# Loads in halves, an FFN split ahead of its Silu, and side loads beside later slabs, in a two-layer block on 8 cores

## The chip, the cores and the metric

The kernel runs on 8 cores of one Trainium2 chip, each core with its own copy of the program and of the inputs. A core has a matrix engine (TensorE, PE in the trace, its weight loads PEld), VectorE (DVE), ScalarE (ACT), GpSimd (POOL) and SyncE (SP), here a queue that issues DMAs. The metric is the device time of the slowest core, in microseconds (us).

## The reference

Two transformer layers on 256 tokens of width 1024, in float32. What matters here:

```python
# first layer
h = rms_norm(x, norm1_gain); proj = h @ w_in        # 9216 columns
...
h2 = rms_norm(x, norm2_gain)
gate, up = split_cols(h2 @ w_ffn_in, (2816, 2816))
x = x + (jax.nn.silu(gate) * up) @ w_ffn_out
# second layer
hn = rms_norm_2(h, norm_mix)
(gq, gk, gv, gr, glr, nq, kc, vc, ks_, vs_, kw, vw, ng) = _split_cols(hn @ w_in_2)
o_gla = (rms_norm_2(o, out_norm).reshape(B, T, GLA_HEADS * GLA_DV) * silu(gr))
...
h = h + peer_ffn(rms_norm_2(h, norm_ffn), peer_wq, peer_subkeys, peer_down, peer_up)
```

## The kernel before

**Slabs.** The weights of the first layer, and a part of the second's, come as 88 slabs of 128 x 2048 floats (1 MB), through a ring of two (`ring`). To reach float32 accuracy on TensorE's faster number format, ScalarE copies a slab to its rounded high part (`split_hi`, L137, `wH`), and VectorE subtracts to get the low part (`split_lo`, L145, `wL`). TensorE then does three matmuls for each tile: high x high, high x low of the activations, low x high (`three`, L149 to L151), 48 matmuls of 256 columns a slab. `split_hi` of slab s waits until the slab has landed and until TensorE has used slab s - 2, whose place in `wH` it takes; `feed` on SyncE (L124) issues slab s once slab s - 2 is split. All engines run their own list in the written order and wait on semaphores.

**Front.** SyncE issues xT in two halves (L435), the gains (L436), slabs 0 and 1, x in two tiles (L439), the logits (L440), then slabs as they come free. ScalarE rounds xT times gain (L528, 8 instructions) and splits slab 0 in two halves (L531); VectorE makes the lows (L578, L593). TensorE runs 52 matmuls on the identity (`keep_warm`, L156) before `first_slab` (L499, L503), which takes slab 0 as all high-part matmuls of a column tile and then the low ones. After `split_hi` of slab 1, ScalarE waits for x and squares it (L536); GpSimd takes the root, VectorE builds two diagonals (L599), TensorE spreads the root over a row (L515) ahead of slab 2, and VectorE scales with it what it evicts (L584).

**FFN.** 22 slabs (from `s_in`), each with a gate tile and an up tile. For tile i VectorE evicts gate and up (L1496, L1497), ScalarE applies Silu (L1448), VectorE multiplies and splits (`finish_tile`). ScalarE's loop takes, for each slab after the first, `split_hi` of the next slab and then this slab's Silu; the first round has only the Silu. The gate of tile 0 waits for the root's row (L362), which TensorE makes in the middle of the second slab (L357). After slab `s_in + 2` SyncE issues twelve side loads in one go: `place`, `mem_in` (two tiles), `memT`, `subk` and eight gains (L1319 to L1326). From then on `after_slab` adds a slab of `w_own` beside every fourth slab, up to five.

**Second layer.** The last tile of the FFN is added, x is turned into psum banks (`last_norm`, a `RawNorm`), ScalarE and VectorE make its high and low (L331, L336), and TensorE takes the first slab (L1571 and what follows) with `three` for each k, waiting for the low of each pair. Later ScalarE does gelu, the gates' Sigmoid, a split, Silu of gr (L1771) and Exp (L1773); VectorE's product L1875 waits for the Exp, and TensorE's GLA scores (L1670) for the product. After about 680 us every core picks and gathers its experts (1 MB a token, 32 tokens).

Of the kernel before, what the change touches and what calls it, by code (L numbers as in the profile page):

```python
# [9 lines left out]
ALU = mybir.AluOpType  # L10
ACT = mybir.ActivationFunctionType
AX = mybir.AxisListType

P = 128
T = 256
# [62 lines left out]
def build(nc, ins, out):  # L78

    top = ExitStack()  # L80
    with top:
# [123 lines left out]
        dma_in, x_landed, first_hi, norm_lo = (sem(n) for n in ("dma_in", "x_landed", "first_slab_hi", "norm_lo"))  # L205
        x_scaled, root_spread = sem("x_scaled"), sem("root_spread")

# [223 lines left out]
        with nc.Block(no_gpsimd_drain=True) as block:  # L431
            @block.sync
            def _(sp):
                for i in range(2):
                    sp.dma_start(xT[:, 4 * i:4 * i + 4, :], ins["xT"][:, 4 * i:4 * i + 4, :]).then_inc(dma_in, 16)  # L435
                sp.dma_start(gains[:, :, :], ins["gains"]).then_inc(dma_in, 16)  # L436
                feed(sp, -1)
# [50 lines left out]
            def _(pe):  # L488
                def first_slab():
                    w = weights_of(0, KD)  # L490
                    for c in range(2):
                        cols_ = slice(c * P, (c + 1) * P)
                        for k in range(KD):
                            if c == 0 and k % 4 == 0:
                                pe.wait_ge(first_hi, KD + k // 4 + 1)
                            if c == 0:
                                pe.wait_ge(norm_lo, k + 1)
                            for half in range(2):
                                pe.matmul(psum[:, 0, c * T:(c + 1) * T], w[0][:, k, cols_], src_raw[half][:, k, :],  # L499
                                          start=(k == 0 and half == 0), stop=False)  # L500
                        pe.wait_ge(split_ready, 1)
                        for k in range(KD):
                            mm = pe.matmul(psum[:, 0, c * T:(c + 1) * T], w[1][:, k, cols_], rawH[:, k, :],  # L503
# [21 lines left out]
            def _(act):  # L525
                act.wait_ge(dma_in, 16 * 3)
                for k in range(KD):
                    act.activation(rawH[:, k, :], xT[:, k, :], ACT.Copy, scale=gains[:, 0, k:k + 1]).then_inc(first_hi, 1)  # L528
                act.wait_ge(slab_landed[0], 16)
                for i, half in enumerate(FIRST_HALF):  # L530
                    act.activation(wH[:, 0, half], ring[:, 0, half], ACT.Copy).then_inc(first_hi, 1)  # L531
# [7 lines left out]
                for s in range(1, N_WIN_TURNED):  # L539
# [1920 lines left out]
```

## Time and profile before

| | |
|---|---|
| median of 3 runs | 812.92 us (812.64 to 813.65) |
| profiled execution | 809.03 us |
| its span (slowest core, core 3) | 807.3 us |
| spans of the 8 cores | 795.7 to 807.3 us |
| busy on core 3: PE / PEld | 735.2 / 640.0 us |
| DVE / ACT / POOL | 463.0 / 338.8 / 84.2 us |
| DMA | 166.21 MB, mean 206 GB/s |

The table is of one execution. TensorE is busy for 91% of the span, but that share is an average: up to about 680 us it goes from slab to slab, and at the end it waits for gathers. A wait of TensorE in the slab part moves everything behind it. [...]

### The profile page before, as it was taken

To read this page: it belongs to the slowest core of one execution; us is meant where nothing else is said; L and a number is where in the kernel's file an instruction comes from. 1 tells how busy PE (TensorE), PEld (TensorE's weight loads), DVE (VectorE), ACT (ScalarE), POOL (GpSimd) and SP (SyncE) were. 2 spreads that over 40 slices of the span, in tenths; PEclk is the share of its full clock that TensorE was granted. 3 is DMA by queue.
4 is the path that set the end of the run, shared out by engine and by line. 5 is a ranking of instruction groups with operands and counts; after the bars stand their busy time and mean duration, and the time that the engine had idled before them with its cause. 6 is when DMAs were issued, how large, how long until landed. Compare 5 with 4: busy or idle time off the path is not lost. (4 is left out here: it accounts for less than half of the span.)

```text
span 807.3 us, 13365 instructions; the slowest of 8 cores (795.7 to 807.3 us)
## 1 busy us (share of the span) xinstructions
PE 735.2 (91%) x5800; PEld 640.0 (79%) x5800; DVE 463.0 (57%) x678; ACT 338.8 (42%) x396; POOL 84.2 (10%) x121
## 2 busy tenths in 40 slices
PE   9999999999899999997899999999899999339875
PEld 9999999999798889997899999887888766213221
DVE  3575687584456547645477777545656112766444
ACT  4355656425589975353334343432537111010000
POOL 0500006001000000000000000003210001414310
PEclk9999999999899999999899999999998988555555
DMA  8554555514133344448666655556759996399995
GB/s 233 187 191 175 178 189 175 191 57 152 54 105 105 105 158 157 157 157 233 233 215 253 216 210 204 208 187 205 284 165 321 316 345 243 119 318 342 338 343 212
DMA packets 24778, 166.21 MB, mean 206 GB/s; under 512 B 3341, under 2 KB 3893, under 8 KB 5264
## 3 DMA queue, kind: packets, MB, share of 16 engines
q1 hardware_dynamic: 19248, 129.09, 46.1%
q0 software_dynamic: 5456, 36.25, 13.3%
q8 instruction: 46, 0.75, 0.4%
q14 instruction: 12, 0.10, 0.0%
q10 hardware_dynamic: 16, 0.01, 0.0%
HBM read 165.20 MB, written 0.14 MB: 205 GB/s over the span
## 5 line engine op out<-in xcount | busy, mean ns | idle before, releaser
L145 DVE TENSOR_TENSOR wL<-ring,wH 128x2048 fp32r<-128x2048 f32 x87 | 199.4, 2292 | 147.7 <-ACT wH L137 147.6
L149 PE MATMUL psum<-inH,wH 128*128 128x256 f32 x728 | 210.4, 289 | 11.9 <-DVE wL L145 10.7
L150 PE MATMUL psum<-inL,wH 128*128 128x256 f32 x728 | 207.7, 285 | 0.0
L151 PE MATMUL psum<-inH,wL 128*128 128x256 f32 x728 | 207.6, 285 | 0.0
L137 ACT ACTIVATE wH<-ring 128x2048 fp32r<-128x2048 f32 x87 | 165.9, 1907 | 97.8 <-PE psum L151 80.9
L149 PEld LDWEIGHTS psum<-inH,wH 128*128 128x128 f32 x728 | 141.4, 194 | 15.0 <-DVE wL L145 12.2
L150 PEld LDWEIGHTS psum<-inL,wH 128*128 128x128 f32 x728 | 141.3, 194 | 0.0
L151 PEld LDWEIGHTS psum<-inH,wL 128*128 128x128 f32 x728 | 141.3, 194 | 0.0
L149 PE MATMUL psum<-wH,inH 128*128 128x256 f32 x368 | 106.1, 288 | 0.8 <-PEq L1001 0.4
L151 PE MATMUL psum<-wH,inL 128*128 128x256 f32 x368 | 104.8, 285 | 0.0
L150 PE MATMUL psum<-wL,inH 128*128 128x256 f32 x368 | 104.8, 285 | 0.0
L149 PEld LDWEIGHTS psum<-wH,inH 128*128 128x128 f32 x368 | 71.4, 194 | 2.7 <-issue 1.5
L150 PEld LDWEIGHTS psum<-wL,inH 128*128 128x128 f32 x368 | 71.4, 194 | 0.0
L151 PEld LDWEIGHTS psum<-wH,inL 128*128 128x128 f32 x368 | 71.3, 194 | 0.0
L1448 ACT ACTIVATE gate<-gate 128x256 f32<-128x256 f32 x22 | 9.2, 417 | 74.5 <-DVE gate L1496 74.4
L2176 PE MATMUL psum<-hn_parts,pick_rows 64*128 64x512 f32 x64 | 37.9, 693 | 0.1
L2222 ACT ACTIVATE acts<-dots 128x1 f32<-128x1 f32 x32 | 6.5, 203 | 74.6 <-DVE dots L2341 74.6
L149 PE MATMUL psum<-wH,act_H 128*128 128x512 f32 x88 | 34.8, 396 | 0.0
L2176 PEld LDWEIGHTS psum<-hn_parts,pick_rows 64*128 64x128 f32 x64 | 15.7, 304 | 24.0 <-issue 23.5
L150 PE MATMUL psum<-wL,act_H 128*128 128x512 f32 x88 | 34.7, 395 | 0.0
L151 PE MATMUL psum<-wH,act_L 128*128 128x512 f32 x88 | 34.7, 395 | 0.0
L156 PE MATMUL psum<-ident 128*128 128x128 f32 x204 | 29.7, 300 | 2.8 <-POOL ident L448 1.6
(483 smaller groups left out, 1077.9 us busy)
## 6 DMA issues: line engine op xcount, KB each, us to landing
ring<-in_w_stream SPq DMA_DIRECT2D x88, 1024.0 KB, 5.8
own_ring<-in_w_own SPq DMA_DIRECT2D x15, 1024.0 KB, 15.1
ring<-in_w_own SPq DMA_DIRECT2D x4, 1024.0 KB, 20.6
own_late_h<-in_w_own SPq DMA_DIRECT2D x4, 1024.0 KB, 18.1
own_late_l<-in_w_own SPq DMA_DIRECT2D x3, 1024.0 KB, 13.4
w<-in_cmp_w POOLq DMA_DIRECT2D x2, 1024.0 KB, 10.2
x<-in_w_own SPq DMA_DIRECT2D x2, 1024.0 KB, 9.2
xT<-in_xT SPq DMA_DIRECT2D x2, 512.0 KB, 5.3
```

The source lines that it names most:

```text
L137: act.activation(wH[:, slot, :], ring[:, slot, :], ACT.Copy).then_inc(hi_ready, 1)
L145: dve.tensor_tensor(wL[:, slot, :], ring[:, slot, :], wH[:, slot, :].bitcast(F32), ALU.subtract).then_inc(split_ready, 1)
L149: pe.matmul(out_, lhs[0], rhs[0], start=start, stop=False)
L150: pe.matmul(out_, lhs[0], rhs[1], start=False, stop=False)
L151: return pe.matmul(out_, lhs[1], rhs[0], start=False, stop=stop)
L156: pe.matmul(psum[:, bank, 0:P], ident[:, :], ident[:, :], start=True, stop=True)
L1448: act.activation(g, g, ACT.Silu).then_inc(silu_ready, 1)
L2176: mm = pe.matmul(psum[:, spread(n).start + c, :], pick_rows[:, n % SETS, :], hn_parts[:, c * 512:(c + 1) * 512], start=True, stop=True)
L2222: act.activation(acts[:, n:n + 1], dots[:, n:n + 1], ACT.Gelu_apprx_tanh).then_inc(R_["gelu_ready"], 1)
```

## The change

Six edits: (1) the gains are issued first, xT's halves and slab 0's halves each have a semaphore (the first three of `own_landed`, so the later waits on these add `LANDED_BEFORE`), and slab 2 is issued ahead of x; (2) 26 fillers and not 52, and slab 1 is taken like slab 0, its high matmuls before its low part is there; (3) ScalarE and VectorE split slab 2 before the squares and the diagonals, and the spread moves from slab 2 to slab 3; (4) in the FFN the split of the third slab goes ahead of the first Silu and of the root's row; the side loads are issued beside slabs 5 to 10; (5) the second layer's first slab does its high-part matmuls first, with other psum banks for the turned x; (6) Silu of gr is a Sigmoid right behind the gates' Sigmoid, and a multiply on VectorE.

```diff
             def _(sp):
+                sp.dma_start(gains[:, :, :], ins["gains"]).then_inc(first_landed[0], 16)
                 for i in range(2):
-                    sp.dma_start(xT[:, 4 * i:4 * i + 4, :], ins["xT"][:, 4 * i:4 * i + 4, :]).then_inc(dma_in, 16)
-                sp.dma_start(gains[:, :, :], ins["gains"]).then_inc(dma_in, 16)
-                feed(sp, -1)
+                    sp.dma_start(xT[:, 4 * i:4 * i + 4, :], ins["xT"][:, 4 * i:4 * i + 4, :]).then_inc(first_landed[i], 16)
+                for landed, half in zip((first_landed[2], slab_landed[0]), FIRST_HALF):
+                    sp.dma_start(ring[:, 0, half], w_stream[0, :, half]).then_inc(landed, 16)
+                state["fed"] = 1
+                feed(sp, 0)
...
-                keep_warm(pe, 52, 7)
-                first_slab()
-                for s in range(1, N_WIN_TURNED):
+                keep_warm(pe, 26, 7)
+                first_slab(0, 0)
+                first_slab(1, KD)
+                for s in range(2, N_WIN_TURNED):
                     pe.wait_ge(split_ready, s + 1)
-                    if s == 2:
+                    if s == 3:
...
                 split_hi(act, 1)
+                split_hi(act, 2)
                 act.wait_ge(x_landed, 16 * (NT + 1))
...
                 split_lo(dve, 1)
+                split_lo(dve, 2)
                 dve.wait_ge(rstd_ready, state["x_root"])
...
+                def beside_slab(sp_, s):
+                    i = s - s_in
+                    feed_own(sp_, min(OWN_EARLY, i // 4))
+                    if i in (5, 6):
+                        t = i - 5
+                        sp_.dma_start(mem_in[:, t, :], ins["mem"][0, t * P:(t + 1) * P, :]).then_inc(M_["landed"], 16)
+                    elif i == 7:
+                        sp_.dma_start(place[:, :], ins["place"]).then_inc(O_["constants_landed"], 16)
+                        sp_.dma_start(subk[:, :, :], ins["subkeys"]).then_inc(O_["constants_landed"], 16)
+                    elif i == 9:
+                        sp_.dma_start(memT[:, :, :], ins["memT"]).then_inc(M_["landed"], 16)
+                    elif i == 10:
+                        for q in range(NQ):
+                            for gain, name in ((ffn_gain, "norm_ffn"), (fin_gain, "norm_final")):
...
                 feed(sp, s_in)
-                sp.dma_start(place[:, :], ins["place"]).then_inc(O_["constants_landed"], 16)
...
-                state["after_slab"] = lambda sp_, s: feed_own(sp_, min(OWN_EARLY, (s - s_in) // 4))
+                state["after_slab"] = beside_slab
...
-                for s in range(s_in, s_in + N_FFN_IN):
-                    if s > s_in:
-                        split_hi(act, s + 1)
-                    act.wait_ge(both_ready, gated(s - s_in))
...
+                for s in range(s_in + 1, s_in + N_FFN_IN):
+                    split_hi(act, s + 1)
+                    silu(s - s_in - 1)
+                silu(FT - 1)
...
-                    if i > 0:
-                        split_lo(dve, s + 1)
+                    if i != 1:
+                        split_lo(dve, s + (2 if i == 0 else 1))
                     if i == 0:
                         mid_norm.row(dve, root_row[:, :], 4)
...
                 for k in range(KD):
+                    pe.wait_ge(norm_hi, KD * last_norm.n + k + 1)
+                    for half in range(2):
+                        pe.matmul(psum[:, s_w2 % W2_BANKS, 0:T], w[half][:, k, 0:P], inH[:, k, :],
+                for k in range(KD):
                     last_norm.wait_lo(pe, k | 1)
-                    mm = three(pe, psum[:, s_w2 % W2_BANKS, 0:T], [v[:, k, 0:P] for v in w], [v[:, k, :] for v in src_in],
+                    mm = pe.matmul(psum[:, s_w2 % W2_BANKS, 0:T], w[0][:, k, 0:P], inL[:, k, :],
...
+                act.wait_ge(G_["copied"], 4)
+                act.activation(gla_sig[:, :], own2T[:, 2:6, :].rearrange("p h r -> p (h r)"), ACT.Sigmoid)\
                 split_hi(act, s_w2 + 6)
-                act.wait_ge(G_["copied"], 4)
-                silu = own2T[:, 2:6, :]
-                act.activation(silu, silu, ACT.Silu).then_inc(G_["copied"], 1)
```

SyncE's list at the start of the program, before (`ring` 128x2048 is a whole slab, 128x1024 a half; the first two slabs are 0 and 1):

```order
L435 DMA xT<-in_xT 128x1024 x2
L436 DMA gains<-in_gains 128x72
L124 DMA ring<-in_w_stream 128x2048 x2
L439 DMA x<-in_x 128x1024 x2
L440 DMA lbl<-in_lb_logits 128x16
L124 DMA ring<-in_w_stream 128x2048 x25
```

and now, where the two whole slabs ahead of x are slabs 1 and 2:

```order
L437 DMA gains<-in_gains 128x72
L439 DMA xT<-in_xT 128x1024 x2
L441 DMA ring<-in_w_stream 128x1024 x2
L124 DMA ring<-in_w_stream 128x2048 x2
L445 DMA x<-in_x 128x1024 x2
L446 DMA lbl<-in_lb_logits 128x16
L124 DMA ring<-in_w_stream 128x2048 x24
```

The gains moved to the front, slab 0 is two DMAs, and slab 2 stands ahead of x; since it waits for the split of slab 0, x waits with it.

ScalarE's list from the last norm of w_o's stage into the FFN, before (`wH<-ring` is a `split_hi`, `gate<-gate` a Silu; the first split here is that of the FFN's second slab):

```order
L137 ACTIVATE wH<-ring 128x2048
L331 ACTIVATE inH<-psum,gains 128x256 x2
L1429 ACTIVATE squares,square_sums<-x 128x256 x2
L1448 ACT_TABLE_LOAD
L1448 ACTIVATE gate<-gate 128x256
L137 ACTIVATE wH<-ring 128x2048
L1448 ACTIVATE gate<-gate 128x256
```

and now:

```order
L137 ACTIVATE wH<-ring 128x2048
L334 ACTIVATE inH<-psum,gains 128x256 x2
L1454 ACTIVATE squares,square_sums<-x 128x256 x2
L137 ACTIVATE wH<-ring 128x2048
L1471 ACT_TABLE_LOAD
L1471 ACTIVATE gate<-gate 128x256
L137 ACTIVATE wH<-ring 128x2048
```

The third slab's split stands ahead of the table load and the first Silu, and so each later split ahead of the Silu before it.

VectorE's list there, before (`wL<-ring,wH` is a `split_lo`, `root_row` the root's row):

```order
L351 TENSOR_SCALAR root_diag<-ident,rstd 128x128 x2
L362 COPY root_row<-psum 128x256
L1496 TENSOR_TENSOR gate<-psum,root_row 128x256
L1497 TENSOR_TENSOR both<-psum,root_row 128x256
L145 TENSOR_TENSOR wL<-ring,wH 128x2048
L1496 TENSOR_TENSOR gate<-psum,root_row 128x256
L1497 TENSOR_TENSOR both<-psum,root_row 128x256
L1483 TENSOR_TENSOR act_H<-gate,both 128x256
```

and now:

```order
L354 TENSOR_SCALAR root_diag<-ident,rstd 128x128 x2
L145 TENSOR_TENSOR wL<-ring,wH 128x2048
L365 COPY root_row<-psum 128x256
L1524 TENSOR_TENSOR gate<-psum,root_row 128x256
L1525 TENSOR_TENSOR both<-psum,root_row 128x256
L1524 TENSOR_TENSOR gate<-psum,root_row 128x256
L1525 TENSOR_TENSOR both<-psum,root_row 128x256
L1511 TENSOR_TENSOR act_H<-gate,both 128x256
```

The third slab's low moved ahead of the row, and with it the evictions of tiles 0 and 1 stand one behind the other.

## Rows read from the trace of the kernel before

**Rows 1.** Span and mean granted clock of two cores.

```profile
core 3: 807.3 us, clock 0.906
...
core 5: 805.3 us, clock 0.902
```

**Rows 2.** ScalarE's timeline, 0 to 42 us: start, duration, engine, line, work, [idle before, releaser].

```profile
10.00 3.30 ACT L528 ACTIVATE raw_hi<-xT,gains 128x256 fp32r<-128x256 f32 x8 [7.91 <-DMA gains<-in_gains]
13.21 1.99 ACT L531 ACTIVATE wH<-ring 128x1024 fp32r<-128x1024 f32 x2
...
20.73 1.06 ACT L536 ACTIVATE scT<-x 128x1024 f32<-128x1024 f32 x1 [2.56 <-DMA lbl<-in_lb_logits]
...
34.97 1.92 ACT L137 ACTIVATE wH<-ring 128x2048 fp32r<-128x2048 f32 x1 [5.83 <-PE psum L151]
40.65 1.92 ACT L137 ACTIVATE wH<-ring 128x2048 fp32r<-128x2048 f32 x1 [3.76 <-PE psum L151]
```

**Rows 3.** TensorE's waits, whole span: waited for, us in total, times, longest.

```profile
PE psum L149 <- DVE wL L145: 11.0, 6, 4.0
...
PE psum L1670 <- DVE proj L1875: 2.0, 1, 2.0
```

**Rows 4.** The same: core 3 and core 5, 360 to 400; core 3, 570 to 580.

```profile
PE psum L149 <- DVE wL L145: 8.1, 3, 4.0
...
PE psum L149 <- DVE wL L145: 4.3, 2, 4.0
...
PE psum L149 <- DVE wL L145: 2.1, 1, 2.1
```

**Rows 5.** VectorE's timeline: the front, and FFN's third split.

```profile
14.28 2.36 DVE L593 TENSOR_TENSOR wL<-ring,wH 128x1024 fp32r<-128x1024 f32 x2 [0.40 <-ACT wH L531]
...
24.34 1.88 DVE L599 TENSOR_SCALAR scT<-ident,rstd 128x128 f32<-128x128 f32 x2 [3.84 <-POOL rstd L218]
...
378.55 2.29 DVE L145 TENSOR_TENSOR wL<-ring,wH 128x2048 fp32r<-128x2048 f32 x1 [3.29 <-ACT wH L137]
```

**Rows 6.** TensorE's timeline: the fillers.

```profile
1.60 14.17 PE L156 MATMUL psum<-ident 128*128 128x128 f32 x104 [1.60 <-POOL ident L448]
```

**Rows 7.** DMA issues, 0 to 40 us: tile, queue, count, KB each, median us to landing.

```profile
ring<-in_w_stream SPq DMA_DIRECT2D x7, 1024.0 KB, 6.3
xT<-in_xT SPq DMA_DIRECT2D x2, 512.0 KB, 5.3
x<-in_x SPq DMA_DIRECT2D x2, 512.0 KB, 14.2
```

**Rows 8.** Windows: length, busy of PE, PEld, DVE, ACT, POOL, clock, DMA share, GB/s.

```profile
8.00:12.00 4.00, 4.00 (x38) 4.00 (x37) 1.37 (x4) 2.00 (x5) 0.00 (x0) 1.00 0.98 297
...
376.00:384.00 8.00, 3.98 (x26) 3.77 (x25) 4.05 (x6) 2.92 (x4) 0.00 (x0) 0.87 1.01 277
384.00:388.00 4.00, 4.00 (x31) 4.00 (x31) 0.00 (x0) 0.08 (x1) 0.00 (x0) 0.84 1.02 410
```

**Rows 9.** ScalarE's timeline: the third and fourth FFN slab.

```profile
376.63 1.89 ACT L137 ACTIVATE wH<-ring 128x2048 fp32r<-128x2048 f32 x1
...
387.92 1.91 ACT L137 ACTIVATE wH<-ring 128x2048 fp32r<-128x2048 f32 x1 [6.29 <-DMA ring<-in_w_stream]
```

**Rows 10.** Windows of one us, columns as in rows 8.

```profile
382.00:383.00 1.00, 1.00 (x6) 1.00 (x6) 0.60 (x2) 0.00 (x0) 0.00 (x0) 0.50 1.22 283
...
393.00:394.00 1.00, 1.00 (x7) 1.00 (x6) 0.92 (x3) 1.00 (x1) 0.00 (x0) 0.50 0.00 0
...
575.00:576.00 1.00, 1.00 (x9) 1.00 (x10) 0.30 (x2) 0.84 (x1) 0.67 (x1) 1.00 0.75 262
```

**Rows 11.** SyncE's timeline: the fourth FFN slab's issue (x2 with the next).

```profile
373.80 7.42 SPq L124 DMA_DIRECT2D ring<-in_w_stream  x2
```

**Rows 12.** ScalarE's timeline, second layer: second slab's high; Silu's table load.

```profile
570.50 1.96 ACT L137 ACTIVATE wH<-ring 128x2048 fp32r<-128x2048 f32 x1
...
616.19 1.28 ACT L1771 ACT_TABLE_LOAD   x1
```

More of the change, by code:

```diff
@@ L203, in build @@
         dve_chain, act_chain, pool_chain = Chain("dve_step"), Chain("act_step"), Chain("pool_step")
-        dma_in, x_landed, first_hi, norm_lo = (sem(n) for n in ("dma_in", "x_landed", "first_slab_hi", "norm_lo"))
+        x_landed, first_hi, norm_lo = (sem(n) for n in ("x_landed", "first_slab_hi", "norm_lo"))
         x_scaled, root_spread = sem("x_scaled"), sem("root_spread")
+        own_landed = [sem(f"own_landed{i}") for i in range(OWN_RING)]
+        first_landed = own_landed[0:3]
+        LANDED_BEFORE = (32, 16, 16)
         norm_ready, norm_scaled, norm_turned, norm_hi = (
@@ L493, in first_slab @@
                         for k in range(KD):
-                            if c == 0 and k % 4 == 0:
+                            if s > 0:
+                                pe.wait_ge(hi_ready, s + 1)
+                            elif c == 0 and k % 4 == 0:
                                 pe.wait_ge(first_hi, KD + k // 4 + 1)
-                            if c == 0:
+                            if c == 0 and k >= k_known:
                                 pe.wait_ge(norm_lo, k + 1)
                             for half in range(2):
-                                pe.matmul(psum[:, 0, c * T:(c + 1) * T], w[0][:, k, cols_], src_raw[half][:, k, :],
+                                pe.matmul(psum[:, s, c * T:(c + 1) * T], w[0][:, k, cols_], src_raw[half][:, k, :],
                                           start=(k == 0 and half == 0), stop=False)
-                        pe.wait_ge(split_ready, 1)
+                        pe.wait_ge(split_ready, s + 1)
                         for k in range(KD):
-                            mm = pe.matmul(psum[:, 0, c * T:(c + 1) * T], w[1][:, k, cols_], rawH[:, k, :],
+                            mm = pe.matmul(psum[:, s, c * T:(c + 1) * T], w[1][:, k, cols_], rawH[:, k, :],
                                            start=False, stop=(k == KD - 1))
@@ L538, in _ @@
                     act.wait_ge(norm_ready, t + 1)
-                for s in range(1, N_WIN_TURNED):
+                for s in range(2, N_WIN_TURNED):
                     split_hi(act, s + 1)
@@ L600, in _ @@
                 o.then_inc(norm_scaled, 1)
-                split_lo(dve, 2)
+                split_lo(dve, 3)
                 dve.wait_ge(norm_turned, KD // 2)
                 dve_chain.step(dve, dve.tensor_copy(rstd_row, psum[:, 7, 0:T]))
-                for s in range(2, N_WIN_TURNED):
+                for s in range(3, N_WIN_TURNED):
+                    if s == 3:
+                        evict(0)
+                        evict(1)
                     split_lo(dve, s + 1)
-                    for e in ((0, 1) if s == 2 else (s - 1,)):
-                        evict(e)
-                    if s == 3:
+                    evict(s - 1)
+                    if s == 4:
                         dve.tensor_tensor(xT[:, :, :], xT[:, :, :], rstd_row.unsqueeze(1).to_broadcast([P, KD, T]),
@@ L1083, in build @@
         own_slots = [own_ring[:, i, :] for i in range(OWN_EARLY)]
-        own_landed = [sem(f"own_landed{i}") for i in range(OWN_RING)]
         own_used = sem("own_slab_used")
@@ L1576, in _ @@
                 for k in range(KD):
+                    pe.wait_ge(norm_hi, KD * last_norm.n + k + 1)
+                    for half in range(2):
+                        pe.matmul(psum[:, s_w2 % W2_BANKS, 0:T], w[half][:, k, 0:P], inH[:, k, :],
+                                  start=(k == 0 and half == 0), stop=False)
+                for k in range(KD):
                     last_norm.wait_lo(pe, k | 1)
-                    mm = three(pe, psum[:, s_w2 % W2_BANKS, 0:T], [v[:, k, 0:P] for v in w], [v[:, k, :] for v in src_in],
-                               k == 0, k == KD - 1)
+                    mm = pe.matmul(psum[:, s_w2 % W2_BANKS, 0:T], w[0][:, k, 0:P], inL[:, k, :],
+                                   start=False, stop=(k == KD - 1))
                 mm.then_inc(slab_used, 1)
```

43 lines of the change are left out of this document (24 added, 19 removed).

## The prediction

> **What bounds the kernel now.** I read the spans of the cores first, then TensorE's waits, then the timelines around the longest ones. The slowest core, core 3, spans 807.3 us, core 5 spans 805.3 [rows 1]; the profiled execution is 809.03 us, so 1.7 lie around the span, and the median of the runs shown (812.92) is 3.9 above it. Up to about 680 us the kernel is a queue of weight slabs, each 5.68 us of matmuls: ScalarE's copies wait for TensorE and start that far apart (34.97, 40.65) [rows 2]. So what a change is worth up to there is what it takes out of TensorE's waits and of its stretches at half clock. The waits on the split of a slab sum to 11.0 us in 6 waits and the GLA scores wait 2.0 [rows 3]. Of the 11.0 us, 8.1 lie between 360 and 400 us; core 5 has 4.3 there, with one of 4.0, and 2.1 stand between 570 and 580 [rows 4]. The reader is to see that one long wait is common to all and a second is core 3's own.
>
> **The change, part by part, in core 3's times.**
>
> *First slab.* Today ScalarE starts at 10.00, when the gains land behind both halves of xT; its two half copies of slab 0 start at 13.21 and take 1.99 together [rows 2], VectorE's two lows take 2.36 [rows 5], and the fillers hold TensorE until 15.8 [rows 6], past the moment at which the first half is there (14.2). Afterwards the gains go first, so ScalarE starts on xT's first half, about 5.2 (issued about 1.2; the nearer of two landings with a median of 5.3 [rows 7], so 4 is my estimate) and does the second half at about 8.4. Slab 0 must have landed between about 10 and 13.2 today, since the copies at 13.21 did not wait for it [rows 2]; the queue moves about 300 GB/s in this stretch [rows 8], 1.75 us for half a megabyte. I take 10.2 and 12.1 for its halves. High of half 2 ends at 13.1, its low at 14.35. TensorE has 16 matmuls of high work (5.68 / 48 = 0.118 us each, 1.9) before it needs that low, so from 14.4 it is bound by itself: eight lows 0.95 and the second column tile 2.84 end slab 0 at 18.2, against 15.5 + 5.68 = 21.2.
>
> *Second slab.* It no longer waits for its low part, only for its high (about 17.4 here), and its low ends at about 19.7, before the 1.9 us of high matmuls of its first half are over. It ends at 23.9.
>
> *Third slab.* SyncE now issues slab 2 as soon as slab 0 is split (14.4), ahead of x. Today x's two loads take a median of 14.2 us to land [rows 7] and stand before slab 2. Landing takes 5.8 (the ring's median is 6.3, with x in the queue [rows 7]): 20.2. High 1.92 [rows 2], low 2.29 [rows 5]: TensorE starts at 24.45, idle for 0.5.
>
> *What comes late next.* x lands about 3.5 us after slab 2, at 23.8 instead of 20.7 [rows 2]. Squares 2.4 and the root 1.1 end at 27.5; the two diagonals took 1.88 on VectorE [rows 5], and the low of slab 3 is queued behind them: 29.4 to 31.7. Slab 2 ends at 30.15, TensorE idles 1.5, then does the spread (0.5) and starts slab 3 at 32.25. Today that is 34.97 [rows 2]. **Front: -2.7**, bounded by 0 (if the x chain slips by 2.7 more) and by -4.2 (if no wait before slab 3 is left). Both evictions that moved behind the spread end before slab 4 needs its bank.
>
> *FFN, third split.* Today the Silu of tile 0 waits for VectorE, which waits for the root row; its table load and itself end at 376.6, and only then, at 376.63, starts the high of slab 3 of this stage [rows 9], though the slab was there. Its low ends at 380.84 [rows 5]; TensorE, done at 376.9, stands for 4.0. Afterwards the high starts when slab 1's weights are free (about 370.6), the low ends at about 374.8, ahead of need by 2. The row, gate and Silu shift by 0.8; the high of the fourth slab goes behind Silu 0 at about 377.5, its low ends about 381.5, TensorE needs it at 381.8 to 382.6: covered by 0.3 to 1. **-4.0 on every core.** After this wait the clock is 0.50 (382 to 383 [rows 10]); over 376 to 388 the two windows lack 0.13 x 8 + 0.16 x 4 = 1.7 us of full clock [rows 8]. No idle, no fall: **-1.7 on every core**.
>
> *Memory loads.* The fourth slab is issued at 373.80, behind twelve side loads on SyncE's queue [rows 11], and lands at 387.9 [rows 9]. Now it is issued at about 368.3. On core 3 this ends a wait of 3.8 and a second stretch at 0.50 (393 to 394 [rows 10]), priced as the first: **-5.5 on core 3 only**. The side loads come back beside slabs 5 to 10, with the two of w_own: slabs 4 to 10 of the stage carry 12 MB in 7 x 5.76 = 40.3 us, 311 GB/s. The queue gave 277 with side loads of 1 to 4 KB rows in it and 410 with slabs alone [rows 8]. A slab may land some 2.5 us late before TensorE notices, since highs and lows are done a slab ahead. At 277 the queue falls behind by 5 us at the end of the group, at 310 by none. I take 0.5, and keep 0 and 4 (2.5 of wait and 1.7 of clock) for the range.
>
> *Second layer, first slab.* High first lets it end about 0.7 earlier, but the next slab's high starts at 570.50 [rows 12] behind the eight of the norm, and its split, not the first slab, is what TensorE waits for (2.1 us, in the 11.0). **0**: the gain lies in that wait, which grows to 2.8. If this drops the clock, which core 3 has at 1.00 at 575 today [rows 10], +1.7.
>
> *GLA.* Sigmoid follows the gates' Sigmoid without a table load, and Silu's load (1.28 [rows 12]) goes. The high of the last slab starts 0.3 later, the Exp 1.0 earlier. TensorE's 2.0 us there end with VectorE's product behind both; VectorE is then held by the last split, 0.3 later. **-0.9**, bounds -0.3 and -2.0. The added multiply on VectorE (0.25) lies in a wait for the squares.
>
> [...] In the changed kernel TensorE idles from the end of 26 fillers, about 10.0 (half of the 14.17 us [rows 6] is 7.1, and I add 1.3 because the first fillers run at the lower clock), to 11.4. After a wait of 4.0 us the clock was 0.50; after the 2.1 us up to 574.8 it stayed at 1.00 [rows 10]. So I price these gaps (1.4, 0.5, 1.5) at nothing. [...] As to the halves: two loads of 512 KB landed after a median of 5.3 us, a whole megabyte after 6.3 [rows 7]. [...]
>
> **The sum.** Core 3: -2.7 - 4.0 - 1.7 - 5.5 - 0.9 = -14.8, to 792.5. Core 5 lacks the second wait: -2.7 - 4.0 - 1.7 - 0.9 = -9.3, to 796.0, and ends last. The slowest core so falls by 11.3; less 0.5 for the side loads and 0.3 for cores that now reach the gathers closer together: -10.5. From 812.92: **802.4 us**; a profiled execution would be near 798.5.
>
> **Rivals.**
> A. *The clock falls in the front* (fillers' gap, or the gap before slab 3). For it: the clock falls after 4.0. Against: not after 2.1 [rows 10]. Front -1.0: 804.1.
> B. *The side loads make FFN slabs late.* For it: 277 GB/s against 311 wanted. Against: 410 with slabs alone, and most of the side bytes come in rows of 4 KB or more. A wait of 2.5 and a fall of the clock: 802.4 + 4 = 806.4.
> C. *The end doesn't follow.* The end of the span is expert gathers, bound by DMA; if the cores together are bound by HBM, cores that arrive together take longer, and only the common part less 3 remains: -6, 806.9.
> D. *Slower.* The same as B, but at a rate under 235 GB/s, the small-row loads of slab 10 included: 12.5 MB take 53 us and not 40, 10 us of waits past the slack, with two falls of the clock 13.5; this decides as soon as it exceeds 10.5: 815.9.
> E. *The change doesn't do what it says*: the high of the third FFN slab still waits (for its landing, say), so the 5.7 of wait and clock stay: 808.1.
>
> **Chances.** Forecast 0.57, A 0.15, B 0.13, C 0.09, E 0.03, D 0.03. Within 0.2% (1.6 us, about what a measurement can tell) counts as the same: 0.03, out of the edge of C and E. Faster 0.93, slower 0.04. The range takes in A and B and most of C above; below, the case in which the second wait also sat on the timed slowest core and nothing fills its place (-14.8): 798 to 808.
>
> **What would show it.** Right: TensorE's first real matmul near 11.4 and slab 3 (the one with the spread) near 32; no wait on L145's low between 370 and 400 on any core, and clock 1.00 there; the GLA wait near 1.1; core 5 or 4, not 3, last. Wrong: a clock of 0.50 before 40 us (A); waits on the split between 395 and 440 (B); shorter stages up to 680 but a longer stretch from there to the end (C).

## The result

Seven executions of the changed kernel gave a median of 808.74 us (805.86 to 810.05), seven of the kernel before, beside them, 813.13 (812.27 to 816.36); the ratio is 0.9937 with a 95% interval of 0.9916 to 0.9958. So the change is worth 0.6%, or 5.1 us, and not the 10.5 us that I forecast; 802.4 lies below every run, and the median above the range of 798 to 808. On two other chips the ratio was 0.9954 (0.9938 to 0.9969, 799.03 us) and 0.9938 (0.9914 to 0.9962, 797.81 us).

With either kernel, the cores of some executions had a mean granted clock of 0.76 to 0.89 where the others have 0.90 to 0.93, or stood in a trace at 0.8125 for up to 241 us (core 6 of e5), and outside this first pair the times and medians below leave those executions and cores out.

First the changed kernel's spans (core: span, mean granted clock), which answer [rows 1]:

```profile
core 3: 799.5 us, clock 0.895
...
core 5: 802.0 us, clock 0.890
...
core 7: 806.8 us, clock 0.883
```

The page's row of clocks (40 slices, tenths of full speed), changed kernel:

```profile
PEclk9899998999999999999889888999999999555555
```

The 8s are stretches at 0.8125, of 15.2 us each on core 7, whose row this is. The 5s at the end, in both traces, are the part that waits for gathers (0.50 for 113 to 124 us, over the cores of both). The second trace of the same kernel, on another chip, has none:

```profile
PEclk9999999999999999999999999999999999555555
```

**The front**, core 3 of the changed kernel. ScalarE's timeline (start, duration), to be held against [rows 2]:

```profile
8.69 3.31 ACT L538 ACTIVATE raw_hi<-xT,gains 128x256 fp32r<-128x256 f32 x8 [6.59 <-DMA xT<-in_xT]
11.91 2.23 ACT L541 ACTIVATE wH<-ring 128x1024 fp32r<-128x1024 f32 x2
...
22.35 1.92 ACT L137 ACTIVATE wH<-ring 128x2048 fp32r<-128x2048 f32 x1 [4.91 <-DMA ring<-in_w_stream]
26.71 1.06 ACT L547 ACTIVATE scT<-x 128x1024 f32<-128x1024 f32 x1 [2.44 <-DMA lbl<-in_lb_logits]
...
40.95 1.92 ACT L137 ACTIVATE wH<-ring 128x2048 fp32r<-128x2048 f32 x1 [5.43 <-PE psum L151]
```

Its DMA issues of 0 to 40 us (count, size, median us to landing), beside [rows 7]:

```profile
xT<-in_xT SPq DMA_DIRECT2D x2, 512.0 KB, 7.8
ring<-in_w_stream SPq DMA_DIRECT2D x2, 512.0 KB, 10.1
x<-in_x SPq DMA_DIRECT2D x2, 512.0 KB, 8.3
gains<-in_gains SPq DMA_DIRECT2D x1, 36.0 KB, 1.9
```

The gains took 8.3 us before, behind xT. TensorE's timeline and one-us windows there (length, busy of PE, PEld, DVE, ACT, POOL, clock, DMA share, GB/s):

```profile
1.60 8.60 PE L156 MATMUL psum<-ident 128*128 128x128 f32 x52 [1.60 <-POOL ident L454]
13.02 0.39 PE L507 MATMUL psum<-raw_hi,wH 128*128 128x256 f32 x1 [2.81 <-ACT wH L541]
...
14.00:15.00 1.00, 1.00 (x7) 1.00 (x5) 1.00 (x2) 0.14 (x1) 0.00 (x0) 0.50 0.27 115
15.00:16.00 1.00, 1.00 (x6) 1.00 (x6) 0.40 (x1) 0.48 (x1) 0.00 (x0) 0.50 0.00 0
```

The last of these windows in the kernel before:

```profile
15.00:16.00 1.00, 1.00 (x11) 1.00 (x11) 1.00 (x2) 0.20 (x1) 0.00 (x0) 1.00 0.93 324
```

The reader is to see that xT lands later than before (7.8 against 5.3 us), that the first real matmul starts at 13.0 behind a gap of 2.8 us, that the clock then falls to 0.50, and that the DMA engines, busy for 0.93 of the time before, have nothing to do from 15 to 16, since SyncE holds x and slab 2 back until slab 0 is split. The split of slab 5, which was to come some 2.7 us earlier, starts at 40.95, against 40.65 before [rows 2].

**The waits**, core 3, whole span, beside [rows 3]:

```profile
PE psum L149 <- DVE wL L145: 4.0, 5, 2.5
...
PE psum L524 <- DVE wL L145: 1.5, 1, 1.5
...
PE psum L1703 <- DVE proj L1908: 0.8, 1, 0.8
```

The 11.0 us on the split are 4.0 now, and of them 0.3 lie between 360 and 400 and 2.5 at the second layer (2.1 before, [rows 4]). The window of 376 to 384, beside [rows 8], has TensorE busy for 8.00 of 8.00 at full clock:

```profile
376.00:384.00 8.00, 8.00 (x69) 8.00 (x68) 6.05 (x10) 2.64 (x3) 0.00 (x0) 1.00 0.68 262
```

So the waits in the FFN and before the scores went as forecast, those of the front did not, and the time did not follow. The experiments say why.

### The profile page after: what moved, and what is told of

Read it like the earlier page. It is cut to its first block and busy times, and to the rows that moved or that the text cites. A ratio compares the mean times of both kernels' runs of the same rounds, so it can differ in the third digit from the quotient of the medians.

```text
span 806.8 us, 13264 instructions; the slowest of 8 cores (794.2 to 806.8 us)
## 1 busy us (share of the span) xinstructions
PE 737.9 (91%) x5748; PEld 644.0 (80%) x5748; DVE 463.3 (57%) x679; ACT 337.6 (42%) x395; POOL 82.2 (10%) x121
## 5 line engine op out<-in xcount | busy, mean ns | idle before, releaser
L137 ACT ACTIVATE wH<-ring 128x2048 fp32r<-128x2048 f32 x87 | 166.2, 1910 | 175.0 <-PE psum L151 126.7
L149 PEld LDWEIGHTS psum<-inH,wH 128*128 128x128 f32 x720 | 145.4, 202 | 7.3 <-DVE wL L145 5.3
L150 PEld LDWEIGHTS psum<-inL,wH 128*128 128x128 f32 x720 | 145.6, 202 | 0.0
L151 PEld LDWEIGHTS psum<-inH,wL 128*128 128x128 f32 x720 | 145.4, 202 | 0.0
L149 PE MATMUL psum<-raw_hi,wH 128*128 128x256 f32 x96 | 28.7, 299 | 0.6 <-DVE wL L145 0.6
L1524 DVE TENSOR_TENSOR gate<-psum,root_row 128x256 f32<-128x256 f32 x22 | 9.3, 425 | 33.4 <-PE psum L151 33.4
## 6 DMA issues: line engine op xcount, KB each, us to landing
own_late_l<-in_w_own SPq DMA_DIRECT2D x3, 1024.0 KB, 14.4
```

The costliest lines, as they stand in the source:

```text
L137: act.activation(wH[:, slot, :], ring[:, slot, :], ACT.Copy).then_inc(hi_ready, 1)
L149: pe.matmul(out_, lhs[0], rhs[0], start=start, stop=False)
L150: pe.matmul(out_, lhs[0], rhs[1], start=False, stop=False)
L151: return pe.matmul(out_, lhs[1], rhs[0], start=False, stop=stop)
L1524: dve.tensor_tensor(gate[:, b, :], psum[:, b, 0:T], root_row[:, :], ALU.mult).then_inc(both_ready, 1)
```

## The experiments

There are fifteen runs; one (e1) is the kernel before once more, two (e2, e15) are the changed kernel. To read where time goes I use one yardstick: the start of a split on ScalarE (L137), counted from 0 at slab 1's, so that S4 is slab 5's split (the expectations call S54 and its like "slab 54"). S4 closes the front, S48 to S54 spans the FFN's start, S60 comes behind the moved side loads. Given are medians over the cores of one trace each, of four to eight cores; where the kernel should be the same, they repeat within 0.8 us, so a single difference below that says little. All times in the table are in us.

```
kernel                         S4    S48    S54    S60    S72    S83    S86
before (e1)                  39.5  361.9  405.8  440.5  508.6  576.7  608.8
changed (e2)                 41.2  363.8  399.8  436.0  504.5  572.4  605.1
changed, third (e15)         41.4  363.7  399.8  436.4  504.5  572.9  605.2
front alone (e3)             41.8  363.7  407.3  442.1  510.3  578.8  610.6
all but the front (e4)       39.4  362.5  398.8  434.6  503.0  571.5  603.9
FFN split alone (e5)         39.6  362.4  407.5  442.0  510.9  578.5  610.9
side loads alone (e12)       38.9  361.9  405.1  441.1  509.2  578.4  609.5
split and side loads (e9)    39.4  361.8  398.2  435.1  503.3  571.7  603.6
GLA alone (e10)              39.7  362.1  405.5  440.3  508.3  576.8  609.7
second layer alone (e11)     39.3  361.8  405.3  440.4  508.9  577.1  609.2
changed, 38 fillers (e6)     41.2  364.2  400.4  436.8  505.2  574.0  606.5
changed, x first (e7)        40.8  363.3  399.3  436.9  504.5  573.2  605.3
changed, both (e8)           39.7  362.2  398.8  435.6  503.9  572.5  604.7
e9, loads spread (e13)       39.4  361.8  397.8  433.1  501.8  570.1  602.0
e13 and mended front (e14)   39.3  362.1  398.0  433.3  501.5  570.9  601.1
```

### Is it the clock? Both kernels again, front and rest apart

The first four kernels ran on one chip: the kernel before and the changed kernel once more, the edits of the front alone, and all the others alone.

> The kernel before, once more, with a profile of its own. In the trace before, 0.8125 of the clock stands only on cores 2 to 5, 35 to 51 us long, near 640 to 690 us; in the trace after, it stands on every core, 108 to 137 us in 9 to 10 pieces, from 25 us on, and core 7 loses about 1.4 us in each piece of 15.2 us. Theory K (the change brings these pieces): none before 600 us here, mean clocks 0.90 to 0.917, time 811 to 814. Rival C (they belong to a chip or an execution): over 100 us of 0.8125 on every core here too, mean clocks near 0.89, and the timed runs 813 to 816.

> The changed kernel, once more. K: 0.8125 on every core, 100 to 140 us, mean clocks 0.88 to 0.90, 806 to 810 us. C: as e1 in the share of 0.8125, little or much of it on both, and where there is little of it the changed kernel takes 798 to 803 us.

> Only the edits of the front (halves, 26 fillers, slab 1 high first, slab 2 ahead of x, spread at slab 3). The traces give -0.6 to -2.6 us at the first slab and -1 to +3 at 50 us, so most of the forecast -2.7 is already lost. K with the front as its cause: 0.8125 on every core from 25 us on, and the time goes up: 813 + 3 to 10 = 816 to 823. K with the FFN as its cause, or C with little 0.8125: 811 to 814.

> All edits but those of the front (FFN split, side loads, second layer, GLA). By the prediction's terms -7.8 us or more: 803 to 806. K with the front as its cause: 803 to 806 and no 0.8125 before 600 us. C with much 0.8125: 805 to 810 beside 813 to 816 for the kernel before. If the cores' being closer together brings it, it starts after 380 us: 808 to 812.

The kernel before took a median of 802.5 us there (13 executions; e1's profiled one 801.71), the changed one 799.03, ratio 0.9954. Front alone: 804.65, ratio 1.0028 (1.0017 to 1.0038), so slower. All but the front: 796.66 over three executions (796.32 to 796.87), ratio 0.9924 (0.9904 to 0.9944). No core of these four traces (e1 to e4) shows 0.8125, so K falls: the change does not bring it. C said right that it belongs to a chip or an execution, and had the changed kernel's time (798 to 803). Neither had the kernel before's: 811 to 814 for K and 813 to 816 for C, where it took 802.5. The shortfall is in the kernel: the front costs 2.2 and doesn't give 2.7, and the rest gives 5.8 and not the 6.1 (core 5) to 11.6 (core 3) of its terms.

TensorE's waits of 0 to 60 us in the front-alone kernel, on core 2, which has the longest one:

```profile
PE psum L524 <- DVE wL L145: 4.0, 1, 4.0
PE psum L507 <- ACT wH L541: 2.2, 1, 2.2
```

Over the eight cores the wait before slab 0 (L507) is 2.2 to 3.8 us and that before slab 3 (L524) 0.6 to 4.0; every core has 0.50 for 3.4 to 6.8 us from about 11.5 to 18, and three have it again at 34 to 42.

### The front: the gap, x, or the bytes

```diff
-                keep_warm(pe, 26, 7)
+                keep_warm(pe, 38, 7)
...
                 state["fed"] = 1
-                feed(sp, 0)
+                feed(sp, -1)
```

The first pair is e6, the second e7 (slab 2 is issued behind x, by the next `feed`), both are e8.

> The changed kernel with 38 fillers in place of 26: 12 more at 0.22 us hold TensorE until 12.2 to 12.8 us, so that the gap before slab 0 (2.2 to 3.8 us in the trace of the front alone) falls to under 1 us, and the clock of 0.50 at 12 to 18 us should go. G (the gap and the clock behind it are what the front loses): 1.7 us earlier on most cores, 2.0 faster than the changed kernel. X (x, which lands last, sets the start of slab 3): slab 0 ends earlier, but the wait ahead of slab 3 grows from 0.6 to 4.0 by the same 1.7 us, and the time stays within 1 us of the changed kernel.

> The changed kernel with x and the logits issued ahead of slab 2, as before the change (SyncE no longer holds them back until slab 0 is split): x should land near 17 to 19 us instead of 24 to 27, and the low of slab 3 come some 3 us earlier. X: the waits ahead of slab 3 (0.6 to 4.0 us) go, a second stretch at 0.50 with them, and the slowest cores gain most: 2 to 3 us faster than the changed kernel. G: slab 2 lands later in its place, and the time stays within 1 us.

> Both: 38 fillers and x ahead of slab 2. X and G together: slab 3 starts about 3 us earlier than in the kernel before and no clock of 0.50 is left ahead of 40 us, as the prediction had it: front -2.7, so 802.5 - 6.0 - 2.7 = 794, 5 us faster than the changed kernel. If slab 2's landing (20 to 21 us) is the floor of the front: 796 to 797, the time of all edits without the front's.

e6: the gap before slab 0 is 0 to 1.8 us and 0.50 is left near 15 us on one core only, but the median wait on L524 is 2.6 (1.3 in e2) and S4 stays at 41.2. X was right. e7: no core waits on L524 any more, but slab 2's split comes at 23.8 and not 22.3, S4 is 40.8 (four cores), the gap is 2.8 to 4.4 and the clock falls on every core; G was right. e8: S4 is 39.7, 1.5 less than the changed kernel and within the noise of the kernel before, as its floor had it. Executions on that chip took 808.2 to 809.2 (before), 802.4 and 803.9 (e6), 803.3 (e7), 800.9 and 801.1 (e8), too few to rank them by time; this part goes by S4. With gap and lateness both out of the way the front is back where it started, and no further; e8 has its wait one slab earlier. TensorE's waits of 0 to 45 us, then ScalarE's timeline, e8, core 3:

```profile
PE psum L149 <- DVE wL L145: 1.8, 1, 1.8
...
7.90 3.31 ACT L538 ACTIVATE raw_hi<-xT,gains 128x256 fp32r<-128x256 f32 x8 [5.80 <-DMA xT<-in_xT]
...
21.83 1.92 ACT L137 ACTIVATE wH<-ring 128x2048 fp32r<-128x2048 f32 x1 [4.67 <-DMA ring<-in_w_stream]
```

Slab 2 lands at 21.8 on this core. Over the cores that split starts at a median of 22.8 in the kernel before, of 22.3 and 21.5 in the two traces of the changed kernel (e2, e15), and of 23.2 in e8, with x ahead of it. The forecast needed 20.2. Medians of the landings, each load's last byte, from e1 (before), e2 (changed) and e8:

```
           xT, halves    slab 0        slab 1  slab 2  x      logits  slab 3
e1         5.5, 7.0      12.0          15.3    22.7    16.9   18.7    26.0
e2         7.0, 9.0      11.8, 13.1    15.5    22.0    25.0   26.7    29.6
e8         8.0, 9.3      12.0, 13.3    16.3    23.1    18.1   19.9    27.1
```

By slab 1 nothing is gained, and slab 2 gains 0.7 in e2. With x held back its squares end at 29.1 (21.1 in e1), and slab 3 lands at 29.6, just as late; which of the two sets the wait on L524 the runs don't tell apart, as e7 removes both. In e8 the share of the DMA engines on core 3 is 0.98 to 1.04 from 6 to 18 us. So I read it as a floor of bytes: put x behind slab 2 and x and slab 3 are late, put it ahead and slab 2 is late itself. That is argued from these landings; no run has fewer bytes in front.

### The FFN's split and the side loads, each alone and together

```diff
-                    if i > 0:
-                        split_lo(dve, s + 1)
+                    if i != 1:
+                        split_lo(dve, s + (2 if i == 0 else 1))
...
+                for s in range(s_in + 1, s_in + N_FFN_IN):
+                    split_hi(act, s + 1)
+                    silu(s - s_in - 1)
```

This is e5, without the lines that it takes out. e12 is the change's `beside_slab` alone:

```diff
-                state["after_slab"] = lambda sp_, s: feed_own(sp_, min(OWN_EARLY, (s - s_in) // 4))
+                state["after_slab"] = beside_slab
```

And e9 is both.

> The kernel before, with the FFN's third split ahead of the first Silu and of the root's row, and nothing else; the twelve side loads stay where they were. S (the split is the gain): the wait of 4.0 us and the half clock behind it go, -5.7 of the -6.0 that all edits but the front's gave: 796.5 to 798 where the kernel before takes 802.5. L (the side loads are the next limit): the fourth slab is issued 5.5 us earlier but still behind the side loads, a wait on its split of 2 to 4 us comes up near 385 us on some core and takes half back: 799 to 800.

> The kernel before, with the side loads moved, alone. P: the wait of 4.0 us at the third FFN slab stays on every core, as ScalarE's order sets it, and only the waits of 0 to 1.7 us behind it can go; slab 54 at 404.5 to 406, time within 1.5 us of the kernel before. Rival (the side loads in front of the fourth slab were the main loss of the FFN's start): slab 54 at 400 to 402, time -4.

> The kernel before, with the FFN's third split ahead of the Silu and the side loads moved beside slabs 5 to 10, nothing else. P (the pair is needed): no wait over 1.5 us on the split between 360 and 440, and ScalarE's split of slab 54 (median of the cores, 405.8 before) near 398.8, 7 earlier; time 5 to 6 us below the kernel before, nearly all that the edits without the front's gave (-6.0). If the second layer and GLA carried a part of that: -3 to -4.

e5: one execution at 809.75 where the kernel before had 808.2 to 809.2 (the ratio of 1.0073, 1.0007 to 1.014, includes the lower clock on both sides); the split alone gains nothing. S fell, and L's mechanism was right, its price of 2 to 4 us at half the size or less. TensorE's waits on core 3 of e5, 385 to 440 us, ScalarE's and SyncE's timeline and a window:

```profile
PE psum L149 <- DVE wL L145: 7.9, 1, 7.9
...
371.28 2.86 SPq L124 DMA_DIRECT2D ring<-in_w_stream  x2
...
384.44 1.91 ACT L137 ACTIVATE wH<-ring 128x2048 fp32r<-128x2048 f32 x1 [9.43 <-DMA ring<-in_w_stream]
...
387.00:388.00 1.00, 0.00 (x0) 0.00 (x0) 1.00 (x1) 1.00 (x1) 0.00 (x0) 0.50 0.84 352
```

The fourth slab is issued at 371.3, behind the side loads, and lands at 384.4, and TensorE stands for 7.9 us (6.0 to 7.9 over cores 0 to 5). In the kernel before it lands no later, though the third split is; e1, core 5:

```profile
384.39 1.91 ACT L137 ACTIVATE wH<-ring 128x2048 fp32r<-128x2048 f32 x1 [3.59 <-DMA ring<-in_w_stream]
```

Over the cores this split starts, on the landing, at 380.1 to 384.4 in e1 and at 381.9 to 385.1 in e5. So the wait of 4.0 hid a longer one behind it. e12: S54 is 405.1, the 4.0 stay on all eight cores: P right; its time can't be compared, as in all four executions some cores had a mean clock of 0.88 to 0.89 (0.8125 for 160 us in the trace). e9: S54 398.2, 797.85 us, ratio 0.9947 (0.9930 to 0.9965), or 4.3 us by the ratio: S54 as P had it, the time short of P's 5 to 6. Neither half takes anything off S60 alone (442.0 and 441.1, against 440.5).

From S54 to S60 the kernel before takes 34.7 us; with the loads moved it is 35.8 (e4) to 37.6 (e7), 36.2 in e2 and 36.9 in e9. That is their price: 1.1 to 2.9 us, where I had 0.5. ScalarE's timeline on core 0 of e9:

```profile
403.86 1.91 ACT L137 ACTIVATE wH<-ring 128x2048 fp32r<-128x2048 f32 x1 [4.07 <-DMA ring<-in_w_stream]
411.95 1.92 ACT L137 ACTIVATE wH<-ring 128x2048 fp32r<-128x2048 f32 x1 [5.87 <-DMA ring<-in_w_stream]
418.35 1.92 ACT L137 ACTIVATE wH<-ring 128x2048 fp32r<-128x2048 f32 x1 [4.18 <-DMA ring<-in_w_stream]
```

8.1 and 6.4 us between splits that should stand 5.76 apart, each released by a landing.

### GLA and the second layer, each alone

```diff
-                act.activation(silu, silu, ACT.Silu).then_inc(G_["copied"], 1)
+                act.activation(gla_sig[:, :], own2T[:, 2:6, :].rearrange("p h r -> p (h r)"), ACT.Sigmoid)\
...
```

That is e10, with the multiply on VectorE; e11 has the change's loop over `inH` and then `inL` at the second layer's first slab, with its psum banks.

> The kernel before, with the Sigmoid of gr in place of Silu, alone. TensorE waits 0.8 and not 2.0 for the scores, and less half clock follows: the diagonal's product 1.2 to 1.9 us earlier. Q (the queue of w_own slabs, busy 0.99 to 1.02 in every window from 600 to 670, sets what follows): waits on landings of w_own grow by as much, and the time is -0.5 or less, the same within what can be told. T (TensorE sets it): -1.2 to -1.9.

> The kernel before, with the second layer's first slab high first, alone. The wait on the next split grows from 2.1 to 2.5. N (nothing comes of it): split of slab 83 within 0.3 us of 576.7. H (the longer wait lets the clock fall on more cores, or the order costs by itself): slab 83 at 577.2 to 578.4, time +0.5 to +1.7, partly hidden by the w_own queue.

e10: ratio 0.9998 (0.9986 to 1.0011), so a gain of at most 1.1 us, where T had 1.2 to 1.9. TensorE's wait for the scores is 0.8 and not 2.0, and the products with the diagonal (L1696 in the kernel before) start at a median of 625.0 against 627.3 in e1, 2.3 earlier (six cores of e10); on two of these six the half clock near 615 is gone too. Then it is lost again: the first product of `cells` (L2189) starts at 683.7 against 683.4. Q was right. TensorE's waits of 600 to 690 us on core 3 of e10 (the same core of e1 has none on w_own):

```profile
PE psum L1118 <- DMA own_late_l<-in_w_own: 2.0, 1, 2.0
PE psum L1118 <- DMA own_late_h<-in_w_own: 1.4, 1, 1.4
```

And the windows of the kernel before (e1, core 3) show what is full there, the last but one column:

```profile
600.00:610.00 10.00, 10.00 (x78) 9.04 (x78) 6.93 (x11) 8.18 (x11) 0.00 (x0) 1.00 0.97 297
...
640.00:650.00 10.00, 8.55 (x120) 5.35 (x109) 1.81 (x3) 1.67 (x3) 0.00 (x0) 1.00 1.00 335
650.00:660.00 10.00, 9.26 (x65) 8.33 (x64) 1.76 (x4) 0.94 (x3) 0.00 (x0) 1.00 0.99 342
660.00:670.00 10.00, 9.07 (x140) 5.45 (x140) 1.16 (x3) 0.48 (x1) 0.00 (x0) 1.00 1.00 342
```

From 600 to 670 the 16 DMA engines are busy for 0.90 to 1.02 of the time with slabs of w_own. TensorE is busy for 8 to 10 of each 10 us as well, so it looks like the bound. But time taken from it comes back as waits for landings, on some cores: those on w_own sum to 2.8 to 3.4 us on cores 1, 3 and 5 of e10, which reach `cells` at 685.6 to 687.1, and to 0 to 1.0 on cores 0, 2 and 4, which reach it at 680.6 to 681.8 (0 to 1.8 us over the cores of e1). That the queue is the bound rests on these waits and on the time of this one edit; no run makes the queue lighter.

e11: ratio 0.9998 (0.9973 to 1.0023), the wait 2.5 us, S83 577.1 against 576.7: N and H can't be told apart at this size; no worth of the edit can be seen.

### Two steps mended

```diff
-                    if i in (5, 6):
-                        t = i - 5
+                    if i in (6, 10):
+                        t = (i - 6) // 4
...
-                    elif i == 9:
+                    elif i == 14:
                         sp_.dma_start(memT[:, :, :], ins["memT"]).then_inc(M_["landed"], 16)
-                    elif i == 10:
+                    elif i in (17, 18, 19, 21):
```

Beside that `place` stays at 7, `subk` goes to 11, and the eight gains come two at a time. e13 is e9 with this; e14 is e13 with the front of e8; e15 is the changed kernel.

> The FFN's split ahead of the Silu, as in e9, but with the side loads spread over slabs 6 to 21 of the stage, at most about 1 MB of them beside one slab in three. B (side loads packed beside slabs 5 to 10 make slabs land late): the 2.2 us that stand between slab 54 and slab 60 in e9 (398.2 to 435.1, where the kernel before took 34.7 for it) shrink to under 1, slab 72 at 501 to 502 and not 503.3, time 1 to 2 us below e9, 7 below the kernel before. Rival (any side load in this stage costs its bytes): the 2.2 us are only spread, slab 72 at 503 again, time as e9.

> e13 with the changed front, mended by 38 fillers and by x ahead of slab 2. Floor (the bytes in front of slabs 2 and 3, 5 to 6 MB at about 300 GB/s, set the start whatever TensorE does): ScalarE's split of slab 5 at a median of 39.3 to 40.2 as in the kernel before (39.5), time within 1 us of e13. Prediction's view: 36.8 to 37.5, time 2.5 below e13.

> The changed kernel a third time, for the clock of 0.8125. If the change brings it, 100 us or more of it on each core. If it belongs to the chip or the execution (it was absent in the second trace of the changed kernel, and stood for 160 us on pairs of cores in other kernels, before and changed alike): none or on pairs of cores only, and where none, 798 to 800 us.

e13: S54 to S60 takes 35.3 us (a price of 0.6), S72 is 501.8: B right, most of the price is in the packing. 796.01 us, ratio 0.9912 (0.9892 to 0.9931), so by the ratio 7.1 us faster than the kernel before, and 1.8 faster than the changed kernel on the same chip. e14: S4 is 39.3, so the floor holds and the prediction's 36.8 to 37.5 was not reached; 795.37 us, ratio 0.9906 (0.9886 to 0.9927), which can't be told from e13. e15: no 0.8125 on any core, 797.66 to 798.3 us: the change doesn't bring it.

## Why the prediction was wrong, step by step

**What bounds the kernel.** Right from about 40 to 600 us (without the FFN's wait, e9 is 7.6 us ahead of e1 at S54 and 5.2 at S86), wrong ahead of it (the landings of the front) and behind it: I read the part up to 680 as a queue of slabs bound by TensorE. From 600 to 670 us the DMA engines are full with slabs of w_own (0.90 to 1.02, e1), and savings are partly given back. All edits but the front's are 7.4 us ahead at L1696 (619.9 against 627.3), 5.5 ahead at `cells` (677.9 against 683.4), and 5.8 ahead in time. Rival C named the effect, with the gathers as its place; here 1.9 us are lost before any gather, and no run shows what bounds the gathers of all cores together.

**First slab.** Failed in its term for xT's landing: I took about 4 us for the first half and started ScalarE at 5.2. It started at 8.69. With the gains ahead of it and slab 0 in two halves behind it, xT's halves land 1.5 and 2.0 us later than before (e2 against e1), although no more bytes are queued; which of the two edits does that no run separates. That moved the first matmul from the forecast 11.4 to 13.0 and the gap from 1.4 to 2.8, and the clock fell: **rival A's mechanism came on top**, in the half clock of 3.4 to 6.8 us. I had priced the gap at nothing because core 3 kept 1.00 behind a wait of 2.1. The same wait stands on all eight cores, and in the very trace that I read it from six of them (all but 3 and 4) show 0.50 at its end; in e1 three do (3, 6 and 7). I had read one core's row, and it was one of the two exceptions. Before slab 0, over the 64 cores of the eight traces with the changed front, the 20 gaps of 0 to 1.2 us left the clock at 1.00, the 36 of 2.2 us or more were all followed by 0.50, and of the eight between (1.3 to 2.1) five were. So halved fillers cost clock here (0.50 behind the gap of 2.8 us). Rival A's front of -1.0 is the forecast's -2.7 less one fall of the clock at my price of 1.7; no run shows it, and what the front measured at S4 is a loss of 1.7 (e2) and 2.3 (e3). The fillers ended at 10.2, near the forecast 10.0: in the kernel before, on core 3, 16 of their records start from 1.6 to 5.0 us (421 ns is the median length) and 38 from 7.8 to 11.9 (275 ns), so the first go at half the rate. The clock row has 1.00 in both stretches; that a lower clock was the reason was my reading.

**Third slab, and what comes late next.** I read slab 2 as held up by x. On core 3 it is issued at 15.5, not 14.4, and lands at 22.3, 6.9 us later and not 5.8; in e2 that is 0.7 us ahead of the kernel before, where I had counted on more than 2. What ScalarE then waits for is the logits, behind x: they are there at 26.7, not 23.8. SyncE holds x and the logits until slab 0 is split, the DMA engines run empty meanwhile (15 to 16 us), and slab 3 is late with them. So the low of slab 3 ends a wait on L524 of 0.6 to 4.0 us (e3). **This is the term that failed most**: the front was -2.7 with bounds 0 and -4.2, and it measured +1.7 to +2.3 at S4 and +2.2 in time (e3), outside its bounds, since I had let no bound go above nothing.

**FFN, third split.** Right in its mechanism: the wait is gone on every core, and so is the half clock (0.50 for 3.4 to 6.8 us near 380 in e1; 1.00 on all eight cores of e9 from 365 to 400). S48 to S54 shrinks from 43.9 to 36.4 (e9), 7.5 us, where the two common terms say 5.7. But it rests on the side loads, which I treated as a matter of core 3 alone: without their move the term is zero (e5), and the slab behind them is late on all eight cores. This term came out near right by luck, because both edits were in it.

**Memory loads.** Core 3's second wait (-5.5, of which 2.0 reached the sum) was one execution's: in e1 the waits of 385 to 440 us sum to 0 to 1.7 on every core. The side loads' new place, 0.5 in the sum, measured 1.1 to 2.9. Rival B's mechanism was there, mostly at half its price, and with a fall of the clock (3.4 us at 0.50) on two cores of e6 alone. A mean rate over seven slabs (311 GB/s) hides that a slab of w_own and the megabyte of `memT` fall beside a single slab.

**Second layer, first slab.** 0, and 0 within 0.4; the wait grew from 2.1 to 2.5, a little less than the forecast 2.8.

**GLA.** The wait fell to 0.8 (1.1 forecast) and TensorE gained 2.3 at L1696, more than the 0.9; the time gained 0.0.

**The sum.** Forecast -10.5, measured -3.5 on the chip of e1 and e2. The table splits both along the program: the changes of the medians (e2 less e1) between marks, and the terms that fall there.

```
stretch                       forecast   measured   short by
start to S48 (front)              -2.7       +1.9        4.6
S48 to S54 (FFN, core 3's)        -7.7       -7.9       -0.2
S54 to S60 (side loads)           +0.5       +1.5        1.0
S60 to S86                           0       +0.8        0.8
S86 to L1696 (GLA)                -0.9       -3.0       -2.1
L1696 to cells (w_own)               0       +1.8        1.8
cells to the end                  +0.3       +1.4        1.1
sum                              -10.5       -3.5        7.0
```

Each mark is uncertain by up to 0.8, so the front's 4.6 is clear and the small rows are not. The stretch of -7.7 holds 2.0 for core 3's own wait, which was not there; the 2.2 that the FFN's start gave beyond its terms cover it by luck. On the first chip 5.4 of the 10.5 were missing; there both traces have 0.8125 and no such table can be made. Rival D was never near. E's number (808.1) lies nearest to the measured 808.74, by luck: its mechanism, a third split that still waits, is out on every core. Nor was core 4 or 5 last, but core 7.

What is open: the kernel before took 812 to 816 us on the first chip, 802.5 to 802.6 (medians) on three others, where the mean clocks of its cores were 0.90 to 0.92, and 808.2 to 809.2 on a fourth. Its timed executions on the first chip left no record of the clock, so whether the 10 us are that clock is argued and not shown.

## What to carry to other kernels

Before a wait is priced at its length, find what stands behind it: here the wait of 4.0 us hid a landing that, without it, cost 6 to 8 us (e5), and only taking both away gave 7.6 at S54 (e9). Before a load is held back for another, look whether the queue then runs empty (from 15 to 16 us the DMA engines were busy for 0.93 of the time before, and for 0.00 with x held back). Look at the share of the DMA engines before a saving on another engine is priced: where it was 0.90 to 1.02 from 600 to 670 us, 2.3 us saved on TensorE, itself busy for 8 to 10 of each 10 us, gave nothing in time (e10). Read a one-off (a second wait, a clock that stayed up) on all cores before it enters a sum.

## What the runs showed of the hardware

A third level of the clock, 0.8125. In the first trace of the changed kernel it stands on all eight cores for 108 to 137 us, in pieces of 3 to 45 us. ScalarE's splits on core 7 of that trace, and on core 7 of e2 without it:

```profile
462.89 1.91 ACT L137 ACTIVATE wH<-ring 128x2048 fp32r<-128x2048 f32 x1 [3.61 <-PE psum L151]
469.29 1.91 ACT L137 ACTIVATE wH<-ring 128x2048 fp32r<-128x2048 f32 x1 [4.18 <-PE psum L151]
475.69 1.92 ACT L137 ACTIVATE wH<-ring 128x2048 fp32r<-128x2048 f32 x1 [4.18 <-PE psum L151]
```

```profile
461.18 1.92 ACT L137 ACTIVATE wH<-ring 128x2048 fp32r<-128x2048 f32 x1 [3.54 <-PE psum L151]
466.94 1.92 ACT L137 ACTIVATE wH<-ring 128x2048 fp32r<-128x2048 f32 x1 [3.54 <-PE psum L151]
```

A slab takes 6.40 us and not 5.76, a tenth more, and core 7 is at 618.5 at S86, where e2's median is 605.1. In e7 the cores 2 to 5 had 0.8125 for 159 us in one piece and the other four not at all; in e12 it was cores 2, 3, 6 and 7, for 159 to 163 us. In both it came to two cores of each die (cores 0 to 3 and 4 to 7) and not to the other two, and in e1, e2 and e15 eight cores ran these matmuls without it. What brings it no run shows.

Matmuls in two formats. A filler (L156, 128 columns, f32) leaves two records, and 38 records start from 7.8 to 11.9 us (before, core 3, clock 1.00), so it takes 0.22 us; a slab's 48 matmuls of 256 columns on the rounded high and low parts (fp32r in the rows of the splits) take 5.68 to 5.76 us, 0.12 us each.
